# The opening of a retention and Hyena step: other PSUM banks, VectorE for one modulated set, filter maxima in twos

## The chip, the cores and the metric

The kernel runs on 8 cores of one Trainium2 chip. All cores run the same program on their own data, and none waits for another. Each core has five engines with instruction streams of their own: TensorE (PE, the matrix multiplications), VectorE (DVE), ScalarE (ACT), GpSimd (POOL) and SyncE (SP, here only transfers). They meet through semaphores alone. The metric is the device time of the slowest core in microseconds (us); lower is better.

## The reference

One layer of a diffusion backbone. Each token is normalised, scaled and shifted by vectors that come from a conditioning vector (the modulation), projected once, and then goes through bidirectional retention and a gated long convolution (Hyena), whose filters are computed by a small network. The parts that matter here:

```
m = silu(cond) @ w + b                                  # modulation, 6 x 1024 columns
h = rmsnorm(x, norm1) * (1 + scale1) + shift1
proj = h @ w_in                                         # columns for q, k, v, g, hu, gates
u = short_conv3(hu, conv_w, conv_b, grid_w)             # 3 taps, 1536 channels
hv, hx1, hx2 = split(u, 3)
# filters: h = sin(..sin(z @ w1 + b1) @ w2 ..) @ w3, times a decaying window
k = concatenate([fwd, 0, flip(bwd[1:])]);  k = k / sum(|k|)
z = hx1 * long_conv(hv, k0, b0);  z = hx2 * long_conv(z, k1, b1)
```

Behind that come the retention, the output projections, a second normalisation and a SwiGLU network. The change does not touch those.

## The kernel before, in words

A core works on 1536 tokens in three sets of 512, called a, b (both of one group) and c (of the other group). Channels lie on the 128 partitions, tokens on the free axis. PSUM has eight banks of 128 x 512 f32.

`stage_order()` writes one list of stages, ORDER, by hand. Every engine's program walks that list and carries out what it has to do for each stage, in that order. So the list sets each engine's order of instructions, and an engine that waits holds back all its later stages. The stages of the opening are:

- `z` and `eo`: the filter network. In `eo(i, o)` TensorE makes two banks of filter values (L455), and VectorE multiplies them with the window into `EO` (L1176). There are ten values of i and two of o, so 40 such VectorE instructions.
- `sq` and `rms`: squares on ScalarE (L926), their sum over channels on GpSimd (L1573, L1576), one matmul with ones (L513), and the root on ScalarE (L932, L935).
- `decay`: the retention's decay tables, small instructions on ScalarE (L875 to L879) and VectorE (L1162 to L1169).
- `ada i`: one block of the modulation. Its weights come by a GpSimd transfer (L1565), TensorE multiplies (L482; 32 matmuls of two columns in each of the blocks 0 to 3, 16 in each later one), and VectorE adds the bias and empties the bank (L1218). Blocks 0 to 3 give scale1 and shift1.
- `hx` and `h`: the normalised set on VectorE (L1266), then scaled and shifted into bf16 on ScalarE (L951), eight instructions of each per set.
- `hu t ch`: chunk ch of the projection for one set, eight matmuls (L523). Set a is emptied by ScalarE (L960), set b by VectorE (L1276). There are 12 chunks; "pair n" below is `hu a n` and `hu b n`, 16 matmuls together. Chunks 0 to 3 need the weight block `whu` 0, chunks 4 to 7 block 1, and 8 to 11 block 2.
- `halo` (GpSimd, L1592 to L1595), `cv` (the three taps, L546 to L548, emptied by ScalarE, L984) and `trp`/`trm` (transposes, L555, L556, emptied by L990 and L1282).
- `mx`, `norm`, `sums`: the filters' sum of absolute values. `mx(f, o, n)` takes the larger of two absolute values: `abs` on VectorE for o = 0 (L1187) and on ScalarE for o = 1 (L914), the maximum on VectorE for both (L1191). `norm` adds it up on TensorE into one row of bank 6 or 7 (L463). `sums` copies that row (ScalarE, L894), spreads it over partitions (TensorE, L470) and forms its reciprocal and scaled copies (VectorE, L1197 to L1213). There are ten terms (f, n), which LAGS lists: two of c, eight of s.
- `kd`: the filter's spectra (L502 to L506), later used in the long convolution (`fwd`, L592; `prod`, L1289 to L1297; `inv1`, L607).

Banks are handed out by `Banks.take(name, ring=...)`: each ring (a tuple of bank numbers) has a counter of its own and goes round it. Whoever takes a bank waits until its last owner has been emptied, whatever ring that owner came from. LOW is banks 0 to 3, ALL is 0 to 7, and `early(ch)` is 0 to 5 up to a certain chunk.

Of the kernel before, what the change touches and what calls it, by code (L numbers as in the profile page):

```python
# [125 lines left out]
def stage_order():  # L126
    o = [("win", 0), ("win", 1), ("z", 1, 0), ("z", 1, 1), ("z", 2, 0), ("z", 1, 2), ("z", 2, 1), ("mask",)]
    for i in range(10):
# [10 lines left out]
        if i == 5:  # L139
            o += [("decay",), ("rms", "a"), ("ada", 0), ("ada", 1), ("mod1",)]  # L140
# [11 lines left out]
    terms = [(f, n) for f, n in LAGS]  # L152
    side = {0: [("mx", f, o, n) for f, n in terms[:4] for o in range(2)],
            1: [("mx", f, o, n) for f, n in terms[4:8] for o in range(2)] + [("ada", 4), ("load", "ada", 8), ("ada", 5), ("load", "ada", 9)],
            2: [("norm", f, o, n) for f, n in terms[:2] for o in range(2)] + [("sums", "c", 0), ("sums", "c", 1)] + [("norm", f, o, n) for f, n in terms[2:6] for o in range(2)]
            + [("mx", f, o, n) for f, n in terms[8:] for o in range(2)] + [("ada", 6), ("load", "ada", 10), ("ada", 7), ("load", "ada", 11)],
            3: [("norm", f, o, n) for f, n in terms[6:] for o in range(2)] + [("sums", "s", 0), ("sums", "s", 1), ("ada", 8)],
            4: [("ada", 9), ("kd", 0, "c", 0), ("kd", 1, "c", 0)] + [("sq", "c", k) for k in range(4)],
            5: [("ada", 10), ("ada", 11)] + [("sq", "c", k) for k in range(4, 8)], 6: [("rms", "c")],
# [83 lines left out]
def lay_out(known):  # L243
# [124 lines left out]
    MX = {(f, o, n): bf((102400 if f == "c" else 83968) + 512 * (2 * n + o), 512) for f, n in LAGS for o in range(2)}  # L368
    ZT = fl(79360, 1280)[0:33, :]; PW1 = fl(81920, 64)[0:33, :]; PW2 = fl(82048, 128)[0:64, :]
    WA = [bf(12288, 8, 512), bf(22016, 8, 512), bf(38400, 8, 512), bf(42496, 8, 512)] + [bf(38400 + 2048 * (i % 4) if i < 8 else (42496, 44544, 100352)[i % 3], 8, 256) for i in range(16)]  # L370
# [56 lines left out]
    def mod_load(i):  # L427
        return L_wa[i] if i < 4 else L_wa[4 + i % 4] if i < 12 else L_wa[8 + (i - 12) % 3]


    def early(ch):
        return (0, 1, 2, 3, 4, 5) if ch < 4 else ALL

    def tensor_program(pe):
# [50 lines left out]
        def kd(o, f, b):  # L485
# [3 lines left out]
            for q in (1, 3, 0, 2):  # L489
                ps = B.take("kd", o, f, b, q, ring=ALL)  # L490
# [24 lines left out]
        def hu(t, ch):  # L515
            ps = B.take("hu", t, ch, ring=ALL if t == "c" else (6, 7) if t == "a" and ch < 2 else early(ch))
# [41 lines left out]
        def tr(name, ch, sign):  # L558
            ps = B.take(name, ch, ring=ALL)
# [1451 lines left out]
```

## Time and profile before

| what | us |
|---|---|
| median of 3 runs | 994.27 (993.5 to 996.53) |
| the profiled execution | 991.83 |
| span of its slowest core, core 5 | 990.3 |
| the other cores' spans | 982.7 to 990.2 |
| TensorE busy on core 5 | 894.8 |
| VectorE, ScalarE, GpSimd busy | 458.2, 380.0, 148.9 |

The span is the time from the first to the last instruction of a core. A busy engine is one with an instruction in it, so "busy" says nothing of its speed: a 128x512 matmul counts the same way at either level of TensorE's clock. The rows that the prediction rests on follow behind the change.

### The profile page before, as it was taken

To read this page: it belongs to the slowest core of one execution; us is meant where nothing else is said; L and a number is where in the kernel's file an instruction comes from. 1 tells how busy PE (TensorE), PEld (TensorE's weight loads), DVE (VectorE), ACT (ScalarE), POOL (GpSimd) and SP (SyncE) were. 2 spreads that over 40 slices of the span, in tenths; PEclk is the share of its full clock that TensorE was granted. 3 is DMA by queue.
4 is the path that set the end of the run, shared out by engine and by line. 5 is a ranking of instruction groups with operands and counts; after the bars stand their busy time and mean duration, and the time that the engine had idled before them with its cause. 6 is when DMAs were issued, how large, how long until landed. Compare 5 with 4: busy or idle time off the path is not lost.

```text
span 990.3 us, 14461 instructions; the slowest of 8 cores (982.7 to 990.3 us)
## 1 busy us (share of the span) xinstructions
PE 894.8 (90%) x4722; PEld 414.7 (42%) x4722; DVE 458.2 (46%) x890; ACT 380.0 (38%) x636; POOL 148.9 (15%) x248
## 2 busy tenths in 40 slices
PE   3755979998997999988998989999999999999994
PEld 0211444443453445544544434444444444444442
DVE  3694453646536715846676654541123222322224
ACT  3537334453465336465356443431114111231111
POOL 4526326211235300010000200200000000000000
PEclk9998789999999999999999999999999999999998
DMA  9979921231534980592242299999220002100022
GB/s 163 206 103 153 187 85 49 78 122 22 65 49 75 156 128 1 118 135 47 86 141 73 54 202 171 202 158 163 41 54 1 32 32 75 33 11 32 33 85 96
DMA packets 76914, 91.98 MB, mean 93 GB/s; under 512 B 3016, under 2 KB 54920, under 8 KB 76586
## 3 DMA queue, kind: packets, MB, share of 16 engines
q0 software_dynamic: 50032, 45.88, 33.4%
q1 hardware_dynamic: 26810, 45.18, 14.8%
q8 instruction: 41, 0.67, 0.3%
q14 instruction: 31, 0.25, 0.1%
HBM read 121.19 MB, written 15.73 MB: 138 GB/s over the span
## 4 chain that ended last, share of the span: by engine, by line
PE 81%; DVE 7%; ACT 4%; issue 3%; DMA 2%; POOL 2%; DVEq 0%; ACTq 0%; POOLq 0%; SPq 0%
PE ps L829 23%; PE ps L840 12%; PE ps L523 7%; PE ps L783 7%; PE ps L670 5%; PE ps L810 4%; PE ps L502 3%; PE ps L799 3%; PE ps L592 3%; PE ps L663 2%; PE ps L607 2%; PE ps L620 1%; ACT arena L1092 1%; DMA arena<-pw 1%; POOL arena L1576 1%
## 5 line engine op out<-in xcount | busy, mean ns | idle before, releaser
L829 PE MATMUL ps<-arena 128*128 128x512 bf16 x1056 | 228.9, 379 | 0.0
L829 PEld LDWEIGHTS ps<-arena 128*128 128x128 bf16 x1056 | 103.4, 98 | 125.6 <-issue 1.7
L1521 DVE TENSOR_TENSOR arena<-ps,arena 128x512 bf16<-128x512 f32 x66 | 45.7, 692 | 164.4 <-PE ps L829 161.9
L840 PE MATMUL ps<-arena 128*128 128x512 bf16 x528 | 114.5, 379 | 0.0
L523 PE MATMUL ps<-arena 128*128 128x512 bf16 x288 | 78.9, 420 | 18.8 <-DVE sm L1218 14.3
L1124 ACT ACTIVATE arena<-ps 128x512 f32<-128x512 f32 x66 | 39.3, 595 | 143.9 <-PE ps L829 143.7
L783 PE MATMUL ps<-arena 128*128 128x512 bf16 x384 | 91.4, 393 | 3.0 <-ACT arena L1104 3.0
L1497 DVE SCALAR_TENSOR_TENSOR arena<-ps,sm,arena 128x512 f32<-128x512 f32 x48 | 35.9, 751 | 96.9 <-PE ps L840 86.4
L840 PEld LDWEIGHTS ps<-arena 128*128 128x128 bf16 x528 | 51.6, 98 | 62.3
L1113 ACT ACTIVATE arena<-arena 128x512 f32<-128x512 f32 x48 | 30.2, 630 | 118.3 <-DVE arena L1497 99.2
L670 PE MATMUL ps<-arena 128*128 128x512 bf16 x288 | 65.8, 379 | 0.0
L783 PEld LDWEIGHTS ps<-arena 128*128 128x128 bf16 x384 | 38.1, 101 | 50.0 <-issue 10.0
L523 PEld LDWEIGHTS ps<-arena 128*128 128x128 bf16 x288 | 29.3, 104 | 60.5 <-issue 36.6
L1470 DVE SCALAR_TENSOR_TENSOR arena<-arena,ps 128x512 f32<-128x512 f32 x48 | 32.2, 686 | 38.2 <-PE ps L799 30.1
L858 ACT ACT_TABLE_LOAD x32 | 41.1, 1283 | 22.3 <-DVE arena L1497 20.2
L799 PE MATMUL ps<-arena 128*128 128x512 bf16 x192 | 45.4, 379 | 0.0
L810 PE MATMUL ps<-arena 128*128 128x512 bf16 x192 | 42.1, 379 | 0.2 <-DVE arena L1477 0.2
L1104 ACT ACTIVATE arena<-ps 128x512 f32<-128x512 f32 x48 | 27.8, 594 | 37.7 <-PE ps L783 37.5
L670 PEld LDWEIGHTS ps<-arena 128*128 128x128 bf16 x288 | 27.4, 98 | 29.5
L1678 POOL DMA_DIRECT2D arena<-w_f x12 | 10.5, 908 | 186.3 <-DVE arena L1462 134.0
L455 PE MATMUL ps<-arena 128*128 128x512 bf16 x40 | 22.3, 592 | 16.3 <-DVE sm L1218 6.9
L984 ACT ACTIVATE arena<-ps,sm 128x512 bf16<-128x512 f32 x36 | 25.8, 745 | 27.5 <-PE ps L548 18.3
(223 smaller groups left out, 1207.4 us busy)
## 6 DMA issues: line engine op xcount, KB each, us to landing
arena<-w_in POOLq DMA_DIRECT2D x11, 1024.0 KB, 17.6
arena<-w_f POOLq DMA_DIRECT2D x10, 1024.0 KB, 31.7
arena<-w_ada POOLq DMA_DIRECT2D x16, 512.0 KB, 6.8
arena<-xT SPq DMA_DIRECT2D x3, 2048.0 KB, 24.5
arena<-xT SPq DMA_DIRECT2D x24, 256.0 KB, 5.5
x1s<-arena SPq DMA_DIRECT2D x24, 256.0 KB, 7.7
arena<-x1s SPq DMA_DIRECT2D x24, 256.0 KB, 2.6
yT<-arena SPq DMA_DIRECT2D x24, 256.0 KB, 2.1
```

The source lines that it names most:

```text
L523: ins = pe.matmul(ps, lhsT=WHU[:, k, ch * 128:(ch + 1) * 128], rhs=HT[t][:, k, :], start=k == 0, stop=k == 7)
L670: ins = pe.matmul(ps, lhsT=w[:, k, h * 128:(h + 1) * 128], rhs=HT[t][:, k, :], start=k == 0, stop=k == 7)
L783: ins = pe.matmul(ps, lhsT=w[oc // 4][:, k, oc % 4 * 128:(oc % 4 + 1) * 128], rhs=HT[t][:, k, :], start=k == 0, stop=k == 7)
L799: ins = pe.matmul(ps, lhsT=w[:, k, oc * 128:(oc + 1) * 128], rhs=src[:, k, :], start=k == 0, stop=k == 3)
L810: ins = pe.matmul(ps, lhsT=WO[:, k, oc * 128:(oc + 1) * 128], rhs=MIXT[:, k, :], start=k == 0, stop=k == 7)
L829: ins = pe.matmul(ps, lhsT=w[cb][:, k, c:c + 128], rhs=HT[t][:, k, :], start=k == 0, stop=k == 7)
L840: ins = pe.matmul(ps, lhsT=WF2[k][:, oc * 128:(oc + 1) * 128], rhs=UT[:, k, :], start=k == 0, stop=k == 21)
L858: act.preload_act_table_set(name)
L1124: act.activation(out=SA[ch % 2], in_=B["fa", t, ch], func=AF.Silu).then_inc(A.sem, 1); A("fa", t, ch)
L1470: v.scalar_tensor_tensor(out=tg, in0=tg, scalar=1.0, in1=B["y", t, oc, i], op0=ALU.add, op1=ALU.mult).then_inc(V.sem, 1); V("m", t, oc, i)
L1497: v.scalar_tensor_tensor(out=out, in0=B[stage, t, oc], scalar=g, in1=old, op0=ALU.mult, op1=ALU.add).then_inc(V.sem, 1); V(what, t, oc)
L1521: v.tensor_tensor(out=UT[:, ch, :], in0=B["fb", t, ch], in1=SA[ch % 2], op=ALU.mult).then_inc(V.sem, 1); V("ut", t, ch)
```

## The change

It does the following.

- The modulation blocks 0 to 3 take banks 6 and 7 in place of LOW. Blocks 0 and 1 move from the middle of the `eo` stages to behind them, together with 2 and 3, so that all four stand in a row on TensorE. On VectorE the eight `hx b` stand between blocks 1 and 2.
- `h b` goes from ScalarE to VectorE, as eight `tensor_scalar` instructions.
- The weight block `whu` 1 is loaded behind modulation blocks 4 and 5 and no longer at the very start.
- The maxima come two terms at a time in chunks 0 to 4, their sums on TensorE one chunk later each (before: the maxima of four terms in chunk 0, four in 1, two in 2). `sums c` moves from chunk 2 to 1, `sums s` from 3 to 5. The results take turns in eight buffers, and from the fifth term on a maximum waits for the sum of the term four before it.
- Modulation blocks 4 to 9, in place of 4 to 11, run among the chunks, two each in chunks 2, 4 and 5. Blocks 10 and 11 join the later ones beside the long convolution, with other buffers.
- `early` gives banks 0 to 5 up to chunk 5 (before: 3). `hu a 0` and `hu a 1`, `kd` of c and the first transposes take that ring too.

```diff
@@ stage_order
         if i == 5:
-            o += [("decay",), ("rms", "a"), ("ada", 0), ("ada", 1), ("mod1",)]
+            o += [("decay",), ("rms", "a")]
...
-        if i == 9:
-            o += [("ada", 2), ("ada", 3)]
+    o += [("ada", 0), ("ada", 1), ("mod1",)] + [("hx", "b", k) for k in range(8)] + [("ada", 2), ("ada", 3), ("load", "ada", 4), ("load", "ada", 5), ("load", "whu", 1)]
     for k in range(8):
-        o += [("h", "a", k), ("hx", "b", k)]
-    o += [("hu", "a", 0)] + [("load", "ada", i) for i in range(4, 8)] + [("load", "whu", 2)] + [("diag", ch) for ch in range(2)]
-    o += [("h", "b", k) for k in range(8)]
+        o += [("h", "a", k), ("h", "b", k)]
+    o += [("hu", "a", 0), ("load", "ada", 6), ("load", "ada", 7), ("load", "whu", 2)] + [("diag", ch) for ch in range(2)]
...
+    side = {0: mx(0), 1: norms(0) + mx(1) + [("sums", "c", 0), ("sums", "c", 1)], 2: [("ada", 4), ("load", "ada", 8), ("ada", 5), ("load", "ada", 9)] + norms(1) + mx(2),
+            3: norms(2) + mx(3), 4: [("ada", 6), ("ada", 7)] + norms(3) + mx(4) + [("kd", 0, "c", 0), ("kd", 1, "c", 0)] + [("sq", "c", k) for k in range(4)],
+            5: norms(4) + [("sums", "s", 0), ("sums", "s", 1), ("ada", 8), ("ada", 9)] + [("sq", "c", k) for k in range(4, 8)], 6: [("rms", "c")],
...
-    late = [("load", "ada", i) for i in (12, 13, 14)]
-    for i in range(12, 20):
+    late = [("load", "ada", i) for i in (10, 11, 12)]
+    for i in range(10, 20):
...
     def early(ch):
-        return (0, 1, 2, 3, 4, 5) if ch < 4 else ALL
+        return (0, 1, 2, 3, 4, 5) if ch < 6 else ALL
...
-            ps = B.take("ada", i, ring=LOW)
+            ps = B.take("ada", i, ring=(6, 7) if i < 4 else LOW)
...
-            ps = B.take("hu", t, ch, ring=ALL if t == "c" else (6, 7) if t == "a" and ch < 2 else early(ch))
+            ps = B.take("hu", t, ch, ring=ALL if t == "c" else early(ch))
...
+            if m >= 4:
+                v.wait_ge(P.sem, P[("norm", LAGS[m - 4][0], o, LAGS[m - 4][1])])
...
+        def h(t, k):
+            if t != "b":
+                return
+            if k == 0:
+                v.wait_ge(V.sem, V["ada", 3])
+            v.wait_ge(V.sem, V["hx", t, k])
+            v.tensor_scalar(out=HT[t][:, k, :], in0=XT[t][:, k, :], scalar1=A1[:, k, 1:2], scalar2=colm[:, k, 1:2], op0=ALU.mult, op1=ALU.add).then_inc(V.sem, 1); V("h", t, k)
```

TensorE from the last filter matmuls to the projection's pair 2, before (L455 filter, L482 modulation, L523 projection, L546 taps):

```order
L455 MATMUL ps<-arena 128x512 x4
L482 MATMUL ps<-arena 128x2 x64
L523 MATMUL ps<-arena 128x512 x32
L482 MATMUL ps<-arena 128x2 x32
L523 MATMUL ps<-arena 128x512 x16
L546 MATMUL ps<-arena 128x512
```

The same place now, where TensorE's line numbers are lower by three (L452 filter, L479 modulation, L520 projection, L460 `norm`, L467 `sums`):

```order
L452 MATMUL ps<-arena 128x512 x4
L479 MATMUL ps<-arena 128x2 x128
L520 MATMUL ps<-arena 128x512 x32
L460 MATMUL ps<-arena 1x512 x4
L467 MATMUL ps<-arena 128x1 x8
L520 MATMUL ps<-arena 128x512 x16
```

Between pairs 0 and 1 (the 32) and pair 2 (the 16) stood the modulation blocks 4 and 5. Now the first sums of the maxima stand there.

VectorE from the last filter products on, before (L1176 filter, L1218 modulation, L1266 `hx b`, L1276 emptying `hu b`, L1187 and L1191 the maxima; the last two rows come eight times, once for each of eight terms):

```order
L1176 TENSOR_TENSOR arena<-ps,arena 128x512 x8
L1218 TENSOR_TENSOR sm<-ps,sm 128x8 x2
L1266 TENSOR_TENSOR arena<-arena 128x512 x8
L1276 CAST arena<-ps 128x8x64 x2
L1187 TENSOR_SCALAR arena<-arena 128x1024
L1191 TENSOR_TENSOR arena<-arena 128x512 x2
```

Now (L1173 filter, L1217 modulation, L1223 and L1225 `mod1`, L1267 `hx b`, L1275 the new `h b`, L1285 emptying `hu b`):

```order
L1173 TENSOR_TENSOR arena<-ps,arena 128x512 x8
L1217 TENSOR_TENSOR sm<-ps,sm 128x8 x2
L1223 TENSOR_SCALAR sm<-sm 128x16
L1225 TENSOR_TENSOR sm<-sm 128x16
L1267 TENSOR_TENSOR arena<-arena 128x512 x8
L1217 TENSOR_TENSOR sm<-ps,sm 128x8 x2
L1275 TENSOR_SCALAR arena<-arena,sm 128x512 x8
L1285 CAST arena<-ps 128x8x64 x2
```

The modulation blocks 2 and 3, for which `h a` waits, now stand behind `hx b`, and `h b` stands behind them.

TensorE around `sums s`, before (L463 `norm`, L470 `sums`, L482 modulation, L523 pair 4):

```order
L463 MATMUL ps<-arena 1x512 x8
L470 MATMUL ps<-arena 128x1 x8
L482 MATMUL ps<-arena 128x2 x16
L523 MATMUL ps<-arena 128x512 x16
L546 MATMUL ps<-arena 128x512
```

Now (L460, L467, L479, and L520 is pair 6; L499 is `kd` of s):

```order
L460 MATMUL ps<-arena 1x512 x4
L467 MATMUL ps<-arena 128x1 x8
L479 MATMUL ps<-arena 128x2 x32
L520 MATMUL ps<-arena 128x512 x16
L499 MATMUL ps<-arena 128x512 x12
```

`sums s` has moved from before pair 4 to before pair 6, right ahead of the spectra that use it.

## Rows read from the trace of the kernel before

**Rows 1.** The page: busy time of each engine, share of span, instructions.

```profile
PE 894.8 (90%) x4722; PEld 414.7 (42%) x4722; DVE 458.2 (46%) x890; ACT 380.0 (38%) x636; POOL 148.9 (15%) x248
```

**Rows 2.** TensorE's waits, 0 to 240 us: for whom, total us, times, longest.

```profile
PE ps L523 <- DVE sm L1218: 14.3, 2, 10.0
PE ps L455 <- DVE sm L1218: 6.9, 1, 6.9
```

**Rows 3.** Timeline of TensorE: start, us, instruction, count, [idle before <- releaser].

```profile
78.87 10.41 PE L523 MATMUL ps<-arena 128*128 128x512 bf16 x24 [1.53 <-ACT arena L951]
89.12 0.94 PE L482 MATMUL ps<-arena 128*128 128x2 bf16 x32
100.05 5.67 PE L523 MATMUL ps<-arena 128*128 128x512 bf16 x16 [9.99 <-DVE sm L1218]
...
108.58 1.91 PE L470 MATMUL ps<-arena 1*128 1x1 f32 x16 [0.59 <-ACT arena L894]
110.42 2.97 PE L463 MATMUL ps<-arena 128*1 128x512 bf16 x8
114.20 5.43 PE L523 MATMUL ps<-arena 128*128 128x512 bf16 x16
...
121.76 1.89 PE L463 MATMUL ps<-arena 128*1 128x512 bf16 x8
124.35 1.91 PE L470 MATMUL ps<-arena 1*128 1x1 f32 x16 [0.70 <-ACT arena L894]
...
131.02 5.55 PE L523 MATMUL ps<-arena 128*128 128x512 bf16 x16 [4.27 <-DVE sm L1218]
...
148.30 0.97 PE L482 MATMUL ps<-arena 128*128 128x2 bf16 x32 [0.47 <-ACT arena L960]
149.13 3.61 PE L523 MATMUL ps<-arena 128*128 128x512 bf16 x16
```

**Rows 4.** TensorE by stretch: window, length, busy (x), granted clock, DMA share, GB/s.

```profile
94.00:98.00 4.00, 0.00 (x0) 0.50 1.03 206
112.00:116.00 4.00, 4.00 (x41) 0.50 0.56 77
149.00:152.00 3.00, 3.00 (x25) 1.00 0.03 5
```

**Rows 5.** Timeline of VectorE: decay, filter, modulation, `hx b`, maxima.

```profile
50.48 0.91 DVE L1162 TENSOR_SCALAR sm<-sm 128x8 f32<-128x8 f32 x1 [6.15 <-ACT sm L877]
54.91 0.23 DVE L1218 TENSOR_TENSOR sm<-ps,sm 128x8 f32<-128x8 f32 x2
55.70 2.49 DVE L1176 TENSOR_TENSOR arena<-ps,arena 128x512 bf16<-128x512 f32 x4
70.59 0.17 DVE L1218 TENSOR_TENSOR sm<-ps,sm 128x8 f32<-128x8 f32 x1 [0.34 <-PE ps L482]
70.70 5.00 DVE L1266 TENSOR_TENSOR arena<-arena 128x512 f32<-128x512 f32 x8
89.99 0.42 DVE L1187 TENSOR_SCALAR arena<-arena 128x1024 uint16<-128x1024 uint16 x1
99.75 0.23 DVE L1218 TENSOR_TENSOR sm<-ps,sm 128x4 f32<-128x4 f32 x2
```

**Rows 6.** ScalarE's timeline: `h a`, then `abs` of five terms.

```profile
70.86 5.75 ACT L951 ACTIVATE arena<-arena,sm 128x512 bf16<-128x512 f32 x8 [3.93 <-DVE sm L1218]
91.37 5.87 ACT L914 ACTIVATE arena<-arena 128x1024 bf16<-128x1024 bf16 x5 [1.24 <-DVE arena L1191]
```

**Rows 7.** VectorE's groups, 12 to 30 us, then 45 to 60 us.

```profile
L1149 DVE TENSOR_SCALAR arena<-arena 128x512 f32<-128x512 f32 x2 | 0.9, 428 | 0.2
...
L1165 DVE TENSOR_SCALAR sm<-sm 128x4 f32<-128x4 f32 x4 | 2.7, 741 | 0.1
```

**Rows 8.** Waits, all engines, 236 to 400 us.

```profile
PE ps L592 <- DVE sm L1218: 2.4, 2, 1.3
```

**Rows 9.** The transfer of weight block `whu` 2, issued at 75 us: size, us to landing.

```profile
arena<-w_in POOLq DMA_DIRECT2D x1, 1024.0 KB, 32.2
```

More of the change, by code:

```diff
@@ L151, in stage_order, with mx @@
+    o += [("hu", "a", 0), ("load", "ada", 6), ("load", "ada", 7), ("load", "whu", 2)] + [("diag", ch) for ch in range(2)]
     o += [("hu", "b", 0), ("hu", "a", 1), ("hu", "b", 1)]
[L152 to L159, printed above, removed]
+    def mx(j):
+        return [("mx", f, o, n) for f, n in LAGS[2 * j:2 * j + 2] for o in range(2)]
@@ new lines, in norms @@
+    def norms(j):
+        return [("norm", f, o, n) for f, n in LAGS[2 * j:2 * j + 2] for o in range(2)]
+    side = {0: mx(0), 1: norms(0) + mx(1) + [("sums", "c", 0), ("sums", "c", 1)], 2: [("ada", 4), ("load", "ada", 8), ("ada", 5), ("load", "ada", 9)] + norms(1) + mx(2),
+            3: norms(2) + mx(3), 4: [("ada", 6), ("ada", 7)] + norms(3) + mx(4) + [("kd", 0, "c", 0), ("kd", 1, "c", 0)] + [("sq", "c", k) for k in range(4)],
+            5: norms(4) + [("sums", "s", 0), ("sums", "s", 1), ("ada", 8), ("ada", 9)] + [("sq", "c", k) for k in range(4, 8)], 6: [("rms", "c")],
@@ L367, in lay_out @@
     ABE = [[bf(56832 + 2048 * o + 1024 * i, 1024) for i in range(2)] for o in range(2)]
[L368 removed]
+    MX = {(f, o, n): bf((19968, 20480, 20992, 21504, 102400, 102912, 103424, 103936)[(2 * m + o) % 8], 512) for m, (f, n) in enumerate(LAGS) for o in range(2)}
     ZT = fl(79360, 1280)[0:33, :]; PW1 = fl(81920, 64)[0:33, :]; PW2 = fl(82048, 128)[0:64, :]
[L370 removed]
+    WA = [bf(12288, 8, 512), bf(22016, 8, 512), bf(38400, 8, 512), bf(42496, 8, 512)] + [bf(38400 + 2048 * (i % 4) if i < 6 else (42496, 44544, 100352)[i % 3], 8, 256) for i in range(16)]
     XT = {"a": fl(92160, 8, 512), "b": fl(83968, 8, 512), "c": fl(92160, 8, 512)}
@@ L489, in kd @@
             for q in (1, 3, 0, 2):
-                ps = B.take("kd", o, f, b, q, ring=ALL)
+                ps = B.take("kd", o, f, b, q, ring=ALL if f == "s" else early(0))
                 pe.wait_ge(*B.free("kd", o, f, b, q))
@@ L558, in tr @@
         def tr(name, ch, sign):
-            ps = B.take(name, ch, ring=ALL)
+            ps = B.take(name, ch, ring=early(ch + 3))
             pe.wait_ge(*B.free(name, ch))
@@ L1236, in kd @@
                 v.wait_ge(P.sem, P["rms", "b"])
+            if f == "c" and o == 0:
+                v.wait_ge(V.sem, V["mx", "s", 1, 7])
             if (o, f, b) == (0, "s", 0):
-                v.wait_ge(P.sem, P["ada", 11])
+                v.wait_ge(P.sem, P["ada", 9])
             if f == "s":
@@ L1548, in vector_program @@
         v.wait_ge(V.sem, V["pwo"])
-        stages = dict(z=z, mask=mask, decay=decay, eo=eo, mx=mx, sums=sums, ada=ada, mod1=lambda: scales("a1", A1, 8, n1g, 1), mod2=mod2, kd=kd, hx=hx, hu=hu, trm=trm,
+        stages = dict(z=z, mask=mask, decay=decay, eo=eo, mx=mx, h=h, sums=sums, ada=ada, mod1=lambda: scales("a1", A1, 8, n1g, 1), mod2=mod2, kd=kd, hx=hx, hu=hu, trm=trm,
                       prod=prod, inv1=inv1, inv2=inv2, cprod=cprod, cinv1=cinv1, cinv2=cinv2, kdec=kdec, cdec=cdec, kv=kv, ckv=ckv,
@@ L1657, in gpsimd_program @@
             load_ada(i)
-        for i in range(2):
+        for i in range(1):
             pool.dma_start(out=WHU[:, :, i * 512:(i + 1) * 512], in_=weights(win_d, 2048 + 512 * i, 512)).then_inc(L_whu[i].sem, 16); L_whu[i]("all")
```

16 lines of the change are left out of this document (8 added, 8 removed).

## The prediction

> **What bounds the kernel now.** I read the page first: TensorE is busy 90% of the span [rows 1], so time can only come from where it stands still, or from where it runs at its lower clock. TensorE's waits of the first 240 us come next: 14.3 us for VectorE's emptying of modulation banks (L1218) in two waits, and 6.9 us more for the same line [rows 2]. The timeline of TensorE says where. After pair 1 and the modulation blocks 4 and 5 (89.12) it stands for 9.99 us, and after block 8 for 4.27 us [rows 3]. VectorE's timeline says why: it starts on the maxima at 89.99 and comes to blocks 4 and 5 only at 99.75, behind eight terms, 1.2 us each [rows 5], while pair 2 wants a bank that such a block still holds. By contrast the 6.9 us of L455 are no loss of TensorE's own: VectorE itself was waiting for ScalarE (6.15 us, for the decay) and was the engine that the filter stages go by.
>
> Then the clock. In the long wait the granted clock falls to 0.50, the lower level of 1.2 GHz, and it is there again from 112 to 116, where TensorE is busy throughout; from 149 on it is 1.00, 2.4 GHz [rows 4]. The same 16 matmuls of a pair show it: 5.67, 5.43 and 5.55 us for pairs 2, 3 and 4, and 3.61 for pair 6 [rows 3].
>
> From the end of pair 1 (89.1) to the start of pair 6 (149.1) pass 60.0 us. Waits are 9.99 + 0.59 + 0.70 + 4.27 + 0.47 = 16.0. The slow clock costs 2.06 + 1.82 + 1.94 on the three pairs and 2.97 - 1.89 = 1.1 on eight sums, 6.9 in all [rows 3]. The other 37.1 us are work that the change keeps, only in another order. So 22.9 us can be had at most.
>
> **Up to the end of pair 1.** Blocks 0 and 1 and `mod1` leave the middle of the filter stages; on VectorE they are 54.91 to 55.70, 0.8 us [rows 5]. The decay still ends at 54.9 and waits for ScalarE as before. Then come 24 instructions of about 0.6 us (four took 2.49, less the overlap), to 69.3, then the blocks and `mod1` (0.8), 70.1, then `hx b` (5.0), 75.1, then blocks 2 and 3. TensorE keeps up: four blocks in a row at 0.94 each [rows 3] from 67.7 on, and banks 6 and 7 come back as VectorE adds blocks 0 and 1. `h a` waits for block 3, so it starts at about 75.5, where it started at 70.86 [rows 6]: 4.7 us late. That is the price in the opening.
>
> What pays for it: `h b` no longer queues on ScalarE. `h a` takes 5.75 us there [rows 6], and TensorE ended the first half of pair 0 0.7 us behind it (76.6 and 78.87 - 1.53 = 77.3 [rows 3]); so now at 82. On VectorE `h b` starts at 75.5 too. The trace has no such instruction. Its bounds are 428 ns (L1149, a scalar operation on f32 of the same shape) and 741 ns (L1165, four columns only, while GpSimd was adding) [rows 7]. So it ends between 78.9 and 81.6, before 82 either way, and costs nothing. The 24 matmuls that are left then run without pauses. Before, they took 10.41 us, of which the last 16 took about 5.4 [rows 3]. Now it is those 5.4 plus eight at 3.61/16, 1.8: 7.2. The sum is 82 + 7.2 = 89.2, against 89.1. I take zero, with bounds of -1 and +4.7.
>
> GpSimd's queue there: two loads of modulation weights, `whu` 1, two more and `whu` 2 stand ahead of the tap tables and of the halos. They are issued from about 72 on, one more issue than before; the first halo is wanted at about 101. `whu` 1 now leaves at about 74 and pair 4 wants it at about 112; `whu` 2 took 32.2 us at its worst place [rows 9]. Nothing waits. SyncE's transfers hang on pair 1, which does not move.
>
> **Pair 1 to pair 6, the new waits.**
> 1. Chunk 1, `sums c`. From the end of pair 1 to the first maximum it takes 0.9, two terms take 2.4 [rows 5], which gives 92.4. ScalarE has the next two terms' `abs` ahead of the row's copy; the last of them waits for that maximum, 1.2 each [rows 6], then the copy: TensorE spreads the sums from 94.2 to 96.1. Of these 7.0 us it works 2.9, so it waits 4.1 (3.3 to 6). Pair 2 starts at 96.1 where it started at 100.05, and at the lower clock, 2.1 as before.
> 2. Chunk 2, blocks 4 and 5: they now take banks 2 and 3, which the taps of chunk 0 have just filled, and ScalarE must empty them. 0.7 (0 to 1.4).
> 3. Chunks 2 to 4, maxima: VectorE does two terms in 2.4 us behind the emptying of its pair, and TensorE wants them one chunk later, behind a pair (3.6) and its taps. Nothing.
> 4. Chunk 5: with six banks, pair 5 needs one that VectorE empties in `kd` of c, behind the last maxima. 0.6 (0 to 2.5).
> 5. Chunk 5, `sums s`: the copy stands on ScalarE behind the emptying of pair 5 and behind squares of set c, which wait for GpSimd. Before, this wait was 0.70, and the longest of that sort 4.27 [rows 3]. I take 2.0, since both things are in its way, and then a second fall of the clock, 1.9 on pair 6, as pair 4 had it behind the same instructions.
>
> Together 7.4 us of waits and 2.1 + 1.9 of slow clock, 11.4 against 22.9: a gain of 11.5.
>
> **Later.** Blocks 10 and 11 move in between the convolution, where eight such blocks cost TensorE 2.4 us of waits [rows 8], 0.3 each. Two more: 0.6. Their matmuls are work in either place. A loss of 0.6 (0 to 2). Behind that nothing changes its order, and TensorE has hardly a gap, so what is gained stays.
>
> **The sum.** 11.5 - 0.6 = 10.9, taken as 11. The profiled execution took 991.83 us, so 980.8; the median of the runs stands 2.44 above that execution, so the time to compare with is 994.27 - 11 = 983.3.
>
> **The rivals.**
> - A, the forecast: 983.3, by itself 980 to 986.5. Chance 0.54.
> - B, the opening is not paid back: `h a` comes 4.7 later and the 24 matmuls find a reason to pause or the lower clock throughout. For it: before, the clock was low at the start of these 16. Against it: only those 4 us of it, and nothing they read is late. 983.3 + 4.7 = 988.0. Chance 0.10.
> - C, slower: the sums in twos become a wait in each of five chunks. If TensorE comes to `norm` before VectorE and ScalarE have the two terms, it waits 0.9 + 2.4, and the pair behind it runs slow, 1.9: 5.2 in each of five chunks, 26, plus 1.3 for the two rounds of copies, 27.3 against 22.9. With the later 0.6 it is 5.0 slower, 999.3. It decides as soon as VectorE's queue runs a chunk behind. For it: `kd` of c, both `sums` and the maxima share that queue. Against it: the terms have a pair and taps as cover, about 5 us for 2.4. Chance 0.08.
> - D, better: the clock does not fall again at pair 6, and the waits are at their lower ends (3.3, 0, 0, 0.7 make 4.0 in place of 7.4), and nothing is lost later: 11 + 1.9 + 3.4 + 0.6 = 16.9 at most, 977.4. With the clock and half of the 3.4 it is 979.7. For it: pair 6 had 0.97 us of modulation in front and ran fast before. Against it: the sums before pair 4 did not. Chance 0.11.
> - E, the wait moves: `sums s` now stands two chunks nearer to the spectra that need it. With 4.3 in place of 2.0 there and 2.5 for pair 5, 983.3 + 4.2 = 987.5. Chance 0.09.
> - F, B and E together with one chunk of C (half of a 5.2, 2.6): 983.3 + 4.7 + 4.2 + 2.6 = 994.8, no change. Chance 0.08.
>
> The Trainium skill, "TensorE: Matmul & The Clock Gate", section "A second HAM failure mode: psum-queue depth-cycling", tells of a kernel whose matmul groups went round the banks with many short pauses, and whose clock swung between its levels, at a loss between bursts. By that rule a smaller ring and sums in five places would give rival C. This trace agrees only in part: short waits (0.59, 0.70) were followed by a low clock, the 0.47 before pair 6 was not [rows 3, 4].
>
> **How the numbers follow.** About 0.3% (3 us) is what a measurement of this kernel tells from none. Faster by more: A, B, D and E, 0.84. Within: F, 0.08. Slower: C, 0.08. The range goes from 977.5 (D with most of its ends) to 991 (B and E with half of their two prices added to a late A); C and most of F are left out.
>
> **What would show it right or wrong.** In the profile after: `h a` starting at about 75.5 with pair 1 still ending near 89; `h b` on VectorE over before 82; the wait of 9.99 gone and two in its place that sum to about 4; pair 2 at about 96 and still 5.5 us long, pair 3 and 4 near 3.6; a wait of about 2 ahead of `sums s`; pair 6 starting at about 135.5. The forecast is wrong if pair 1 ends past 92, if `norm` (L460) waits in more than the first chunk, or if the stretch behind pair 6 is longer than before by more than 4 us.

## The result, and the profile after

The changed kernel takes 987.9 us (median of its runs, 987.0 to 989.1), the kernel before 994.0 in the same session (993.5 to 996.5): a ratio of 0.9941, 95% interval 0.9920 to 0.9962, so about 6 us faster (3.8 to 7.9). The forecast was 983.3, a gain of 11: the direction and the range hold, the size does not; the interval excludes it. In the later sessions the kernel before took 991.9 to 992.7. The profiled execution of after took 989.09 us, its slowest core 987.6. Executions in which one die's cores had a lower granted clock, and took longer for it, are left out of every time and ratio here, in e9 two of the four.

The page's line, as in [rows 1]:

```profile
PE 896.9 (91%) x4722; PEld 417.0 (42%) x4722; DVE 466.9 (47%) x898; ACT 373.9 (38%) x628; POOL 150.0 (15%) x248
```

TensorE's waits on core 1, the slowest, 0 to 240 us, as in [rows 2]:

```profile
PE ps L520 <- ACT arena L948: 4.8, 1, 4.8
...
PE ps L499 <- DVE sm L1217: 2.9, 1, 2.9
...
PE ps L460 <- DVE arena L1190: 2.4, 2, 1.9
PE ps L467 <- ACT arena L891: 2.4, 2, 1.5
```

The 14.3 us for the modulation banks of [rows 2] are gone; 2.9 for the same instruction (now L1217) are there in another place. Timeline of TensorE, core 1 (L520 is L523 of before, L460 is L463, L467 is L470, L479 is L482):

```profile
73.15 11.83 PE L520 MATMUL ps<-arena 128*128 128x512 bf16 x32 [4.76 <-ACT arena L948]
...
86.93 0.71 PE L460 MATMUL ps<-arena 128*1 128x512 bf16 x2 [1.95 <-DVE arena L1190]
88.13 1.01 PE L460 MATMUL ps<-arena 128*1 128x512 bf16 x2 [0.49 <-DVE arena L1190]
90.08 3.54 PE L467 MATMUL ps<-arena 1*128 1x1 f32 x16 [0.94 <-ACT arena L891]
93.55 5.75 PE L520 MATMUL ps<-arena 128*128 128x512 bf16 x16
...
103.08 3.63 PE L520 MATMUL ps<-arena 128*128 128x512 bf16 x16
...
121.51 3.61 PE L520 MATMUL ps<-arena 128*128 128x512 bf16 x16 [1.04 <-DVE arena L1251]
...
129.76 1.91 PE L467 MATMUL ps<-arena 1*128 1x1 f32 x16 [1.48 <-ACT arena L891]
...
132.45 5.08 PE L520 MATMUL ps<-arena 128*128 128x512 bf16 x16
140.44 2.75 PE L499 MATMUL ps<-arena 128*128 128x512 bf16 x12 [2.91 <-DVE sm L1217]
```

Core 1 runs its decay some 3.2 us ahead of the core that [rows 3] show, so 3.2 is added to compare: pair 1 ends at 88.2 (before 89.1), pair 2 starts at 96.75, pair 6 at 135.65. The last row is new: TensorE stands in front of the first spectra of the s filters until VectorE has emptied block 8.

VectorE, core 1. The first row is `hx b` (the 70.70 of [rows 5]), the second the new `h b`; then the sums of the s filters, first output and second:

```profile
67.04 4.91 DVE L1267 TENSOR_TENSOR arena<-arena 128x512 f32<-128x512 f32 x8
...
72.27 4.63 DVE L1275 TENSOR_SCALAR arena<-arena,sm 128x512 bf16<-128x512 f32 x8 [0.18 <-DVE sm L1217]
...
131.63 0.89 DVE L1208 TENSOR_TENSOR arena<-arena 1x512 f32<-1x512 f32 x1
132.63 0.41 DVE L1210 CAST arena<-arena 1x512 bf16<-1x512 f32 x1
133.15 0.68 DVE L1212 TENSOR_TENSOR arena<-arena 1x512 bf16<-1x512 f32 x1
...
134.03 0.95 DVE L1199 TENSOR_SCALAR sm<-sm 128x4 f32<-128x4 f32 x1
...
135.19 1.73 DVE L1208 TENSOR_TENSOR arena<-arena 1x512 f32<-1x512 f32 x1
137.03 1.31 DVE L1210 CAST arena<-arena 1x512 bf16<-1x512 f32 x1
138.44 1.56 DVE L1212 TENSOR_TENSOR arena<-arena 1x512 bf16<-1x512 f32 x1
139.93 0.21 DVE L1217 TENSOR_TENSOR sm<-ps,sm 128x4 f32<-128x4 f32 x2
```

ScalarE's `h a`, for the 70.86 of [rows 6]:

```profile
72.19 5.75 ACT L948 ACTIVATE arena<-arena,sm 128x512 bf16<-128x512 f32 x8 [5.25 <-DVE sm L1217]
```

In VectorE's rows the same three instructions (L1208, L1210, L1212) take 2.0 us in total for the first output and 4.6 for the second, and the emptying of blocks 8 and 9 (139.93) stands behind them. GpSimd adds squares of set c meanwhile:

```profile
133.17 6.29 POOL L1585 TENSOR_TENSOR arena<-arena 128x512 f32<-128x512 f32 x4
```

What single cores show depends on when their inputs landed, so the stages are compared by their means over the eight cores of one profiled execution of each kernel. The convolution's first transform is L592 before and L589 after, its two inverse stages are L607 and L620, now L604 and L617.

```
us (mean of 8 cores)         pair 0   pair 0 to     first to second
                             starts   convolution   inverse stage
before                       70.6     138.1         76.0
after                        74.9     126.5         78.4
e1  blocks 4, 5 alone        70.7     136.0         76.0
e2  blocks 2, 3 first        71.5     126.2         78.3
e3  squares later            75.4     125.4         78.0
e4  two blocks back          75.0     132.9         80.2
e5  h b on ScalarE           74.2     129.4         77.3
e6  blocks 8, 9 first        73.8     128.0         78.3
e7  sums c behind pair 2     74.1     119.5         78.3
e8  e2 + e6 + e7             70.4     124.9         78.6
e9  e2 + e7                  71.0     122.2         78.0
e10 e9, four squares later   70.5     120.7         78.5
e11 e9, blocks in between    70.8     121.5         77.8
e12 e10 + e11, whu 2 later   70.8     120.3         78.4
```

Before to after: the opening starts pair 0 4.3 us later, pair 6 starts 12.2 earlier (146.8 to 134.6), pair 6 to pair 7 takes 4.8 more (14.7 to 19.5), pair 7 to the first inverse stage the same, and the stretch between the inverse stages 2.4 more, which leaves 5.0 at its end (311.3 to 306.3).

The clock after the wait for `prod` that opens that stretch, before (core 5) and after (core 1): window, length, busy (x), granted clock, DMA share, GB/s.

```profile
238.00:242.00 4.00, 4.00 (x13) 0.65 0.57 63
242.00:246.00 4.00, 4.00 (x20) 1.00 0.51 68
```

```profile
226.00:230.00 4.00, 4.00 (x11) 0.50 0.70 83
230.00:234.00 4.00, 4.00 (x17) 0.87 0.39 52
```

The wait is 3.6 us in both; behind it the clock comes back later on these two cores, and the first inverse stage's 64 matmuls take 17.2 us where they took 16.0. It is so on five of the eight cores, and on the mean it makes 0.7 us.

A second fall of the clock stands near the end of that stretch, on five cores of after (1 to 4 and 6) and on none of before. The pause of TensorE in front of it and a window just behind, with the clock in its third column from the right, before (core 5) and after (core 1):

```profile
310.90 0.38 PE L534 MATMUL ps<-arena 128*128 128x512 bf16 x1 [2.44 <-POOL arena L1620]
312.00:316.00 4.00, 2.86 (x16) 1.00 0.01 2
```

```profile
298.02 0.38 PE L531 MATMUL ps<-arena 128*128 128x512 bf16 x1 [2.30 <-DVE sm L1217]
302.00:306.00 4.00, 2.88 (x11) 0.50 0.36 108
```

### The profile page after: what moved, and what is told of

It reads as the page before. It is cut to its first block, busy times and chain, and to the rows that moved or that the text cites. A ratio compares the mean times of both kernels' runs of the same rounds, so it can differ in the third digit from the quotient of the medians.

```text
span 987.6 us, 14474 instructions; the slowest of 8 cores (979.6 to 987.6 us)
## 1 busy us (share of the span) xinstructions
PE 896.9 (91%) x4722; PEld 417.0 (42%) x4722; DVE 466.9 (47%) x898; ACT 373.9 (38%) x628; POOL 150.0 (15%) x248
## 4 chain that ended last, share of the span: by engine, by line
PE 80%; DVE 6%; DMA 5%; ACT 4%; issue 3%; SPq 0%; POOL 0%; DVEq 0%; ACTq 0%; POOLq 0%
PE ps L826 23%; PE ps L837 12%; PE ps L780 7%; PE ps L520 6%; PE ps L667 5%; PE ps L807 4%; DMA arena<-xT 3%; PE ps L499 3%; PE ps L796 3%; PE ps L589 3%; PE ps L660 2%; PE ps L604 2%; PE ps L617 2%; ACT arena L1089 1%; DMA x1s<-arena 1%
## 5 line engine op out<-in xcount | busy, mean ns | idle before, releaser
L520 PE MATMUL ps<-arena 128*128 128x512 bf16 x288 | 73.4, 405 | 6.6 <-ACT arena L948 4.8
L780 PEld LDWEIGHTS ps<-arena 128*128 128x128 bf16 x384 | 38.0, 100 | 53.5 <-issue 13.4
L520 PEld LDWEIGHTS ps<-arena 128*128 128x128 bf16 x288 | 28.7, 102 | 44.6 <-issue 18.1
L452 PE MATMUL ps<-arena 128*128 128x512 bf16 x40 | 22.2, 595 | 17.1 <-DVE arena L1173 12.9
```

What stands on the lines that cost most here:

```text
L520: ins = pe.matmul(ps, lhsT=WHU[:, k, ch * 128:(ch + 1) * 128], rhs=HT[t][:, k, :], start=k == 0, stop=k == 7)
L780: ins = pe.matmul(ps, lhsT=w[oc // 4][:, k, oc % 4 * 128:(oc % 4 + 1) * 128], rhs=HT[t][:, k, :], start=k == 0, stop=k == 7)
```

## Experiments

All times are to be held against 991.9 to 992.7 for the kernel before in the sessions of these runs; each ratio is to that kernel in the same session. The changed kernel ran in the first session only (987.9 us, 0.9941), where the kernel before took 1.3 to 2.1 us more than later. So a distance to the changed kernel is best taken from the two ratios, and one below 2 us says little by itself.

### e1: two blocks moved, nothing else

In the kernel before, blocks 4 and 5 go behind pair 2:

```diff
-            1: [...mx of terms 4:8...] + [("ada", 4), ("load", "ada", 8), ("ada", 5), ("load", "ada", 9)],
-            2: [...norm of terms 0:2...] + ...
+            1: [...mx of terms 4:8...],
+            2: [("ada", 4), ("load", "ada", 8), ("ada", 5), ("load", "ada", 9)] + [...norm of terms 0:2...] + ...
```

> The kernel before with one edit: modulation blocks 4 and 5 stand behind pair 2's taps and no longer before pair 2. Theory: the wait of 9.99 us hung on these two blocks alone, behind eight maxima on VectorE. Then pair 2 starts within 1 us of the end of pair 1, runs at the upper clock (3.6 us and not 5.67), and the start of the long convolution moves 8 to 12 us forward. Rival: the maxima themselves are the wait, so another instruction takes it (the first sums, or the taps of chunk 1 whose halo waits for VectorE), and less than 4 us are gained.

Measured: 989.3 us, ratio 0.9973 (0.9960 to 0.9986). TensorE, core 5:

```profile
79.55 14.49 PE L523 MATMUL ps<-arena 128*128 128x512 bf16 x40 [1.53 <-ACT arena L951]
100.56 0.56 PE L482 MATMUL ps<-arena 128*128 128x2 bf16 x16 [5.21 <-ACT arena L960]
```

Pair 2 does follow pair 1 at once (40 matmuls in a row), but 5.21 us stand behind it in front of block 4, and the 4.27 of [rows 3] before pair 4 is still there. About 2 us are gained at the convolution (the table) of the 10 that went, so the rival held: the long wait was not the two blocks' place alone. That the eight terms of maxima in front of everything else must be split is an argument; no run splits them and changes nothing else.

### e2, e3, e4: one part of the changed kernel each

e2 puts blocks 2 and 3 ahead of `hx b`, so that `h a` need not wait for it:

```diff
-    o += [("ada", 0), ("ada", 1), ("mod1",)] + [("hx", "b", k) for k in range(8)] + [("ada", 2), ("ada", 3), ("load", "ada", 4), ...]
+    o += [("ada", 0), ("ada", 1), ("mod1",), ("ada", 2), ("ada", 3)] + [("hx", "b", k) for k in range(8)] + [("load", "ada", 4), ...]
```

> The changed kernel with modulation blocks 2 and 3 ahead of the eight normalisations of set b on VectorE. Theory: these eight (4.9 us) are what makes the modulated set a start late; now it starts 4.5 to 5 us earlier, the end of pair 1 as well, and the device time falls by about 4.5 us against the changed kernel. Rival: set b then becomes the late one (its eight normalisations and eight modulated tiles end about 9.7 us behind block 3, set a's matmuls 6.5 us behind it), and at most 2 us are gained.

Measured: 985.4 us, 0.9929 (0.9909 to 0.9948), 1.2 less than the changed kernel by the ratios and 2.5 by the times, where 4.5 was expected. Pair 0 starts 3.4 us earlier on the mean, and the stretch behind it is the same (126.2 against 126.5). The price in the opening shows in the stages, and it was avoidable.

e3 takes all squares of set c out of chunks 4 and 5 (`sq c` to chunk 6, `rms c` to 7, `hx c` to 8, `h c` to 9).

> The changed kernel with the squares of set c and their sums on GpSimd one to two chunks later, behind the sums of s and not around them. Theory: in the changed kernel the second of the sums of s takes VectorE 6 us where the first took 2.6, because GpSimd adds 128x512 tiles at that time; TensorE then waits 2.9 us for a modulation bank before the first spectrum, and 1.5 us for the copied row. Both shrink: under 0.5 us and under 1 us, together 2.5 to 3.5 us earlier at the convolution. Rival: the small instructions are slow for another reason, or the wait moves to set c's statistics two chunks later, and the convolution starts within 1 us of where it does now.

Measured: 988.6 us, 0.9947 (0.9911 to 0.9984), the same as the changed kernel. On core 1 the wait before the spectra is 0.5 instead of 2.9, but a new one stands where set c's statistics come late:

```profile
137.28 2.75 PE L499 MATMUL ps<-arena 128*128 128x512 bf16 x12 [0.50 <-DVE sm L1217]
...
158.59 1.02 PE L499 MATMUL ps<-arena 128*128 128x512 bf16 x4 [1.49 <-ACT arena L957]
```

On the mean pair 6 to pair 7 fell from 19.5 us to 15.3. Pair 7 to pair 8 grew from 13.8 us to 16.4 on this core and 18.1 on core 5. The wait is caused by the squares, and moving all of them pays it elsewhere.

e4 leaves eight blocks for the convolution and puts blocks 10 and 11 back into chunk 5.

> The changed kernel with modulation blocks 10 and 11 back among the chunks (chunk 5), ten blocks beside the convolution made eight again. Theory: the stretch from the first inverse transform to the last one grew by 2.3 us on every core because of the two blocks (banks held behind VectorE's and ScalarE's queues); here it is back at 76.0 us, and the chunks get 1 to 1.5 us longer, a gain of about 1 us in all. Rival: that stretch stays at 78 us since its other timing is what changed, and the time is the same or 1 us longer.

Measured: 995.2 us, 1.0023 (1.0013 to 1.0033): slower than before, by 2 us. TensorE, core 5:

```profile
143.06 0.56 PE L479 MATMUL ps<-arena 128*128 128x2 bf16 x16 [2.44 <-DVE sm L1196]
...
147.46 5.96 PE L520 MATMUL ps<-arena 128*128 128x512 bf16 x16 [3.83 <-DVE sm L1217]
```

With the sums in chunk 5, block 10 wants a bank that the sums hold, and pair 6 the banks of blocks 10 and 11. The inverse stretch did not come back to 76.0 (80.2), but its parts differ from the changed kernel's: no core has the second fall of the clock near its end, while TensorE pauses 2.3 us more in it and the clock is low for longer at its start. So e4 does not clear the two blocks. The second fall stands in no kernel with eight blocks there (before, e1, e4) and in every one with ten, on five cores or more.

### e5: `h b` back on ScalarE

```diff
-    for k in range(8):
-        o += [("h", "a", k), ("h", "b", k)]
+    o += [("h", "a", k) for k in range(8)] + [("h", "b", k) for k in range(8)]
...
             act.wait_ge(V.sem, V["hx", t, k])
-            if k == 0 and t == "a":
+            if k == 0 and t in ("a", "b"):
```

> The changed kernel with one part undone: the second set's modulation (h b) is done by ScalarE again, behind h a, with everything else as changed. My theory: on the changed kernel h a starts some 4 us later than before, and h b on VectorE beside it is what repays this. Then with h b behind h a on ScalarE (another 5.8 us) TensorE ends pair 1 about 5 us later than in the changed kernel, with pauses in the second half of pair 0, and the time is 988 + 3 to 5, so 991 to 993. Rival: the weights' landing or the banks bound pair 0 and 1, and the engine of h b does not matter: pair 1 ends within 1 us of the changed kernel and the time is 988.

Measured: 989.1 us, 0.9965 (0.9951 to 0.9980). TensorE, then ScalarE, core 1:

```profile
72.42 16.48 PE L519 MATMUL ps<-arena 128*128 128x512 bf16 x32 [4.74 <-ACT arena L945]
```

```profile
71.47 11.38 ACT L945 ACTIVATE arena<-arena,sm 128x512 bf16<-128x512 f32 x16 [5.25 <-DVE sm L1214]
```

Pairs 0 and 1 take 16.5 us instead of 11.8, as expected, and on core 1 3.6 of these 4.7 are left at the convolution (129.4 us behind pair 0, against 125.8). The mean of the cores lost 2.9; pair 5, which ran at the low clock on three cores of the changed kernel, did so on none here. The time lost 1.2, or 2.4 by the ratios, whose intervals overlap, under the 3 to 5 forecast. The traces show what the time shows only weakly: VectorE's `h b` is what repays the late `h a`.

### e6, e7, e8: where the sums stand

e6 puts blocks 8 and 9 ahead of the s filters' norms and sums; e7 moves the c filters' norms and sums behind pair 2; e8 is both with e2:

```diff
# e6
-            5: norms(4) + [("sums", "s", 0), ("sums", "s", 1), ("ada", 8), ("ada", 9)] + ...
+            5: [("ada", 8), ("ada", 9)] + norms(4) + [("sums", "s", 0), ("sums", "s", 1)] + ...
# e7
-    1: norms(0) + mx(1) + [("sums", "c", 0), ("sums", "c", 1)], 2: [("ada", 4), ...] + norms(1) + mx(2),
+    1: mx(1), 2: [("ada", 4), ...] + norms(0) + [("sums", "c", 0), ("sums", "c", 1)] + norms(1) + mx(2),
```

> The changed kernel with modulation blocks 8 and 9 ahead of the norms and sums of the s filters in chunk 5, in place of behind them. My theory: the wait of 2.9 us before the first spectra (TensorE waits for VectorE's emptying of block 8, which stands behind 4.6 us of sums) goes, since VectorE empties the blocks before the sums; the blocks also cover the start of the norms. Pair 6 to pair 7 takes about 16 instead of 19.3 us and the time is 985 to 986. Rival: as when the squares were moved, the wait goes over to the next thing that the sums feed, or to set c's squares, and the time stays at 988.

> The changed kernel with the norms and sums of the two c filters moved from chunk 1 to chunk 2, so behind pair 2. My theory: chunk 1's wait of about 4.8 us before pair 2 (sums that wait for maxima only just begun) goes, since a pair of 3.6 to 5.5 us now covers the maxima; some 1 to 2 us of it come back behind pair 2, for the copies of the row. Pair 6 starts 3 to 4 us earlier, the time is about 984.5. Rival: pair 2 then comes too early for its banks or for ScalarE, as in the kernel with only blocks 4 and 5 moved, where a wait of 5.2 us stood behind pair 2's taps: pair 6 starts at the same time and the time is 988.

> The changed kernel with three moves of order together: blocks 2 and 3 ahead of hx b (2.5 us faster alone), the c filters' norms and sums behind pair 2, and blocks 8 and 9 ahead of the s filters' sums. Theory: the three waits lie one behind the other on TensorE, so the gains add: 988 - 2.5 - 3.5 - 2.5 = 979.5. Rival: VectorE's and ScalarE's queues become the bound once TensorE no longer waits in single places, and only the best of the three counts, about 984.5.

Measured: e6 987.8 us, 0.9948 (0.9928 to 0.9968), no gain. e7 981.5, 0.9888 (0.9868 to 0.9907), nearly twice the gain of the change. e8 983.0, 0.9906 (0.9883 to 0.9930). TensorE of e6 and of e7, core 1:

```profile
133.48 3.60 PE L520 MATMUL ps<-arena 128*128 128x512 bf16 x8
139.18 3.43 PE L520 MATMUL ps<-arena 128*128 128x512 bf16 x8 [2.10 <-DVE sm L1196]
```

```profile
74.67 15.61 PE L520 MATMUL ps<-arena 128*128 128x512 bf16 x48 [4.68 <-ACT arena L948]
...
93.92 1.91 PE L467 MATMUL ps<-arena 1*128 1x1 f32 x16 [0.59 <-ACT arena L891]
...
96.72 5.27 PE L520 MATMUL ps<-arena 128*128 128x512 bf16 x16
```

In e6 the rival held: the second half of pair 6 now wants the bank of the second sums, which VectorE reads only behind the first, and here the first are the slow ones (1.73, 1.30 and 1.56 us for L1208, L1210 and L1212, the second 0.68, 0.41 and 0.68), since GpSimd's adds fall on them. The wait only moves; its cause is the slow sums, not the blocks. In e7 three pairs run in one go and the three waits of chunk 1 (1.95 + 0.49 + 0.94) become one of 0.59. On core 1 pair 6 starts 53.1 us behind pair 0 where it started 59.3 behind; 3.3 of these 6.2 us are pauses (2.8 of them those of chunk 1), the other 3 are the clock: pairs 0 to 2 take 15.6 us in place of 11.83 + 5.75 and the short matmuls of the sums 1.91 in place of 3.54, while pair 3, at 5.27 in place of 3.63, gives 1.6 back. e8 did not add up, for two reasons that its trace shows: pair 6 in two halves, as in e6, and on four cores the weights of block 7, which landed after TensorE wanted them.

### e9 to e12: what is left

e9 is e2 and e7 together. e10 adds the last four squares of set c behind pair 6's emptying, e11 instead sets blocks 4 and 5 between the c filters' norms and sums; e12 is both, and asks for `whu` 2 in chunk 3.

```diff
# e10
-            5: ... + [("sq", "c", k) for k in range(4, 8)], 6: [("rms", "c")],
+            5: ..., 6: [("rms", "c")],
...
+        if ch == 6:
+            o += [("sq", "c", k) for k in range(4, 8)]
         o += [("kd", q, "s", b) for q, b in when.get(ch, [])]
# e11
-    2: [("ada", 4), ..., ("load", "ada", 9)] + norms(0) + [("sums", "c", 0), ("sums", "c", 1)] + norms(1) + mx(2),
+    2: norms(0) + [("ada", 4), ..., ("load", "ada", 9), ("sums", "c", 0), ("sums", "c", 1)] + norms(1) + mx(2),
# e12, beside both
-    o += [("hu", "a", 0), ("load", "ada", 6), ("load", "ada", 7), ("load", "whu", 2)] + ...
+    o += [("hu", "a", 0), ("load", "ada", 6), ("load", "ada", 7)] + ...
-            3: norms(2) + mx(3),
+            3: norms(2) + mx(3) + [("load", "whu", 2)],
```

> The changed kernel with blocks 2 and 3 ahead of hx b and the c filters' norms and sums behind pair 2, but blocks 8 and 9 behind the s filters' sums as in the changed kernel. My theory: the third move of the kernel with all three was its fault (pair 6 in two halves with 2.1 us between them on TensorE), so without it the two gains add: 982.0 - 2.5 = 979.5. Rival: what held the kernel with all three was the modulation weights of block 7, which on some cores land later than TensorE, now earlier, wants them (1.21 us of wait in front of pair 5, and the slow clock in kd and pair 5 behind it): it stays, and the time is 982 to 983.

> The same two moves, and the last four squares of set c issued behind pair 6's own emptying, in place of behind the s filters' sums in chunk 5. My theory: the second of these sums runs on VectorE at less than half speed because GpSimd adds the squares at that time (1.74, 1.30 and 1.56 us where the same three take 0.68, 0.41 and 0.68 alone); with the adds some 4 us later they run at full speed, the wait of 2.9 us before the first spectra falls to about 0.5, and the statistics of set c are ready in time because only half of the squares moved: 2 to 2.5 us faster than without this edit, so 977 to 980. Rival: GpSimd is not the cause of the slow sums, they stay at 4.6 us, and the wait stays; or it goes over to set c's statistics as before: the time is that of the two moves.

> The same two moves, and in chunk 2 blocks 4 and 5 stand between the c filters' norms and their sums, in place of ahead of both. My theory: the blocks' 0.94 us of matmuls then cover the copies of the row on ScalarE, the wait of 0.59 before the sums goes, TensorE has no pause from pair 1 to pair 5, and the clock does not fall on pair 3 (5.3 to 5.7 us for 16 matmuls, 3.6 at the full clock): 0.6 + 1.9 = 2.5 us faster, 977 to 980. Rival: the clock of pair 3 does not hang on that pause but on something longer lasting (the sums, whose matmuls are short, or the thin work around them): pair 3 stays at 5.3 and only 0.6 us are gained at most.

> All moves that gained, together: blocks 2 and 3 ahead of hx b; the c filters' norms behind pair 2, with blocks 4 and 5 between them and their sums; the last four squares of set c behind pair 6's emptying. New: the third part of the projection weights (whu 2, 1 MB), wanted by pair 8 at about 155 us, is asked for in chunk 3 in place of behind the weights of block 7. My theory: the slowest cores are now those where TensorE waits 2.5 to 4.7 us for the weights of block 7, with a slow clock on kd and pair 5 behind it; without whu 2's packets beside them these weights land some 4 us earlier, the wait goes on all cores, and the time falls from 978.5 to 974 to 976. Rival: whu 2 stands behind block 7's weights in its queue and takes no share before them; xT c (2 MB, from SyncE) is what slows them, and the wait stays: the time is that of the kernel before it, 978 to 979, or whu 2 now comes late for pair 8.

Measured: e9 983.7 and 983.6 us, two executions and so no ratio; e10 978.5, 0.9864 (0.9844 to 0.9883); e11 982.4, 0.9904 (0.9870 to 0.9938); e12 978.7, 0.9854 (0.9837 to 0.9870).

e10, VectorE's second sums, core 5, and GpSimd's adds there:

```profile
133.62 0.17 DVE L1201 TENSOR_SCALAR sm<-sm 128x4 f32<-128x4 f32 x1
...
134.00 0.68 DVE L1210 TENSOR_TENSOR arena<-arena 1x512 f32<-1x512 f32 x1
134.78 0.41 DVE L1212 CAST arena<-arena 1x512 bf16<-1x512 f32 x1
135.30 0.68 DVE L1214 TENSOR_TENSOR arena<-arena 1x512 bf16<-1x512 f32 x1
```

```profile
141.67 5.50 POOL L1587 TENSOR_TENSOR arena<-arena 128x512 f32<-128x512 f32 x4
```

With the adds elsewhere the three take 1.8 us again instead of 4.6, the same as without any work beside them (0.67, 0.41, 0.68 in the c filters' sums). The wait of 2.9 before the spectra is 0.6 and 0.5 us on cores 1 and 6 and gone on the others, and the statistics of set c are in time. The theory held. Not all of the 5 us between e9 and e10 is this edit's, though: on the mean of the cores pair 6 to pair 7 fell by 2.0 us and the whole stretch to the convolution by 1.5. The Trainium skill, "GPSIMD Engine Reference", section "8. Key points", says that GpSimd shares its SBUF interfaces with VectorE and contends with instructions in a mode with two ports or with two SBUF inputs. The trace agrees on the two sums, which have two inputs (0.68 to 1.73 and 0.68 to 1.56). The cast and the scalar operation have one input each and were slowed too (0.41 to 1.31, 0.17 to 0.95); in which mode they ran no trace shows.

e9 did not bring the 2.5 us of e2 on top of e7. e12's TensorE, core 1, shows what stood in the way (e9 has it on cores 1, 4 and 7, 2.6 to 2.9 us; the first row is block 6, the second block 7):

```profile
107.10 0.54 PE L481 MATMUL ps<-arena 128*128 128x2 bf16 x16
110.78 0.57 PE L481 MATMUL ps<-arena 128*128 128x2 bf16 x16 [3.14 <-DMA arena<-w_ada]
118.61 5.79 PE L522 MATMUL ps<-arena 128*128 128x512 bf16 x16
```

On the cores where pair 0 starts late, the weights of block 7 land at about 110.8; TensorE wants them at 107.6, waits 3.1, and runs the c spectra and pair 5 at the low clock: pair 5 starts 11.5 us behind block 6, 6.1 on core 3, and takes 2.2 longer, so 7 to 8 us in all. The time is that of the slowest core, so what the others gain does not count. e12's new part failed: without `whu` 2 behind them the weights land hardly sooner (block 7 starts at 110.1 to 111.3 us on the waiting cores, 110.9 to 111.8 in e10). Landings from that queue on core 1 (issues of 73.5 to 75.5 us: size, us to landing, median) come in the order in which they were asked for:

```profile
arena<-w_in POOLq DMA_DIRECT2D x1, 1024.0 KB, 20.4
arena<-w_ada POOLq DMA_DIRECT2D x2, 512.0 KB, 33.2
```

So here what stood behind in the same queue took next to nothing from what was ahead. What makes them later on these cores (33.2 us against 24.9 for the same two blocks on core 0, with `xT` of set c, 2 MB, asked for meanwhile by SyncE) is open; it wasn't tried.

In e11 the wait of 0.59 went, and pair 3 ran at 3.63 us on cores 1, 3 and 4 where it took 4.3 to 5.1 in e9; on the others it took 3.8 to 5.3. So the pause can be part of what decides the clock there, no more than that; it is one execution of each.

e10 and e12 are the fastest versions, 978.5 us and 978.7: 13.5 us less than the kernel before and, by the ratios, 8 less than the changed one.

## Why the prediction was right in direction and too large

**Up to the end of pair 1: right.** `h a` started 4.5 us late by core 1 (mean of the cores 4.3, forecast 4.7), `h b` ended at 76.9, which is 80.1 on the scale of before, inside 78.9 to 81.6, and pair 1 ended at 88.2 against 89.2. The eight instructions took 4.63 us, between the two bounds of [rows 7]. e5's trace shows that it is VectorE's `h b` that pays. What the prediction did not see is that the price could be had back (e2).

**New waits 1 to 4: right.** Chunk 1's sums 1.95 + 0.49 + 0.94 = 3.4 (4.1 forecast, 3.3 to 6); blocks 4 and 5 0.4 (0.7); pairs 3 and 4 none and at the full clock; pair 5 1.04 (0.6).

**New wait 5: half of it missed.** The wait at `sums s` was 1.48 (2.0) and pair 6 ran slow by 1.5 (1.9), both as forecast. But the step weighed only the squares' place on ScalarE. It did not follow what GpSimd does with them: its adds fall on the second sums, which take 4.6 us instead of 1.8 on VectorE; blocks 8 and 9, now behind the sums, are emptied late, and the spectra wait 2.9 us for their bank. The bound of 741 ns in [rows 7], "while GpSimd was adding", was in hand and was used for `h b` alone. So pair 6 to 7 lost 4.8 against 1.9. e3 and e10 show the cause: with the adds elsewhere the sums take 1.8 us. In e6 the slowness stayed with the adds and passed to the first sums, so the blocks' place is not it.

**Pair 6 on the mean.** Core 1 came to it at 135.65, against 135.5 forecast; the mean of the cores gained 12.2 where the forecast's terms give 13.4 (22.9 less 7.4 and 2.1). The arithmetic was done on one core of before, and on cores 2, 4 and 7 of after pair 5 took 5.2 to 5.3 us at the low clock.

**Later: mis-sized.** 0.6 was forecast, for waits; 2.4 was measured between the inverse stages, and none of it is waits: TensorE's pauses there are 8.6 us before and after. 0.6 of it is the two blocks' own matmuls, which stood in front of pair 6 before, so that the 12.2 gained there holds as much; the forecast left them out of both. 0.7 is the clock on the first inverse stage. The other 1.1 is the second fall of the clock, near the end of the stretch. Over its whole length, which reaches into the second inverse stage, an estimate of what that fall costs at most (half of the time at 0.50) is 2.4 us on the mean of the cores and 5.1 on cores 1, 3 and 6. What brings it about isn't shown: a pause of the same length stands in before too, 2.44 against 2.30, without a fall. The runs show only that it comes with ten blocks beside the convolution and not with eight. The slower return at the start of the stretch is another matter, which several kernels with the changed order do not have (e3, e6, e8, e10, e11). "What is gained stays" was the sentence that failed: the stretch that was to keep its time did not.

**Sum.** 13.4 - 1.9 - 0.6 was to leave 11; 12.2 - 4.8 - 2.4 leaves 5.0 at the second inverse stage. Behind that the profiled execution of after is 2.6 us longer on the mean core, in part from the end of the second fall; the kernels compared here, whose code is the same there, take 673.8 to 677.7 us for it, so one execution tells little. The mean core's span over all four executions of after is 982.6 us, against 986.2 for the profiled one of before, so about 4 us less, while the slowest core's time, the metric, fell by 6. That 987.9 still lies in the stated range is owed to the width of the range, which reached down to a gain of 3, and not to the terms for what stands behind pair 6. Rival E had a number nearby (987.5), but its place was wrong: the wait was not at the sums but at the bank behind them. Rivals B and C fell: pair 1 was in time, and L460 waited in the first chunk alone. The rule that stood beside C, from the Trainium skill, "TensorE: Matmul & The Clock Gate", section "A second HAM failure mode: psum-queue depth-cycling", was seen in small: after pauses of 1.0 and 1.5 us (0.7 on core 7) the low clock fell on pair 5 on cores 2, 4 and 7 and on pair 6 on all but cores 2 and 4. D's full clock at pair 6 appeared only on cores 2 and 4, which had paid at pair 5; core 7 paid at both.

## What to carry to other kernels

When an edit takes a long wait away, follow the next bank that each engine's queue releases, and look at what the other engine on the same memory does at that time: three small instructions that took 2.6 times their usual length beside GpSimd's adds held a bank here. Put sums and their copies behind a stretch of matmuls that covers them rather than in front of it; that was worth 5 to 6 us here, about as much as the whole change (e7). Put the clock's falls into the sum for the stages behind the edit as well, even where no wait is longer. And once TensorE comes earlier, check each weight's landing on the cores that start late, since the slowest of eight sets the time.

## What the hardware showed beyond that

GpSimd's own adds were slowed by the meeting as well, 6.29 us for four against 5.50 in e10, where the sums are not beside them. A chunk's worth of pauses cost as much again through the clock: of 6.2 us that e7 gained on core 1, 3.3 were pauses. And the same pause, 1.04 us before pair 5, was followed by 3.61 us for the pair on some cores and 5.3 on others of one execution, so what a short pause costs can't be told from one core.
